# Decays of a linear recurrence's attention: which engine makes them, in which order of levels

## The diff under test

The levels run in another order, 0 (the diagonal), 128, 1, 2, 64, 4, 8, 32, 16. For m = 128, 64 and 32 no differences are made: ScalarE computes exp(±sum + bias) for each half of each block, with the middle (or its negative, which VectorE prepares in `minus`) as bias. For m = 1 the near half's decay is one, so those products are copies and only the far half is subtracted (by VectorE) and exponentiated. GpSimd makes the differences of m = 2, 4, 8 and 16. The scores of m = 64 are written as four 64x64 quarters per head into the off-diagonal quarters of the diagonal's banks, and the two are evicted together under one mask. Four pairs of banks are used. The scores of m = 1 are copied whole, those of other levels under masks.

```diff
     both[:, LEVELS] = np.eye(P)
+    both[:, LEVELS - 1] += both[:, LEVELS]
...
+    levels = [0, P, 1, 2, P // 2, 4, 8, 32, 16]
+    by_bias, by_pool = (P, P // 2, 32), [2, 4, 8, 16]
+    bank_of = {0: 0, P // 2: 0, P: 1, 1: 2, 2: 3, 4: 1, 8: 2, 32: 3, 16: 1}
+    bank_free = {4: 1, 8: 2, 32: 3, 16: 5}
+    taken = [P, 1, 2, P // 2, 4, 8, 32, 16]
...
         @block.gpsimd
         def _(pool):
-            for j in range(2, steps):
-                if j >= 4:
-                    pool.wait_ge(s.scaled, j - 2)
-                differences(pool, j).then_inc(s.apart, 1)
+            for m in by_pool:
+                if at[m] >= 3:
+                    pool.wait_ge(s.scaled, at[m] - 2)
+                for d in range(2):
+                    near_apart(pool, m, d)
+                    last = far_apart(pool, m, d)
+                last.then_inc(s.apart, 1)
 
         @block.scalar
         def _(act):
-            for j in range(1, steps):
-                if j == 1:
-                    act.wait_ge(s.first_apart, 1)
+            for n, m in enumerate(levels):
+                if m == 0:
+                    continue
+                if m in by_bias:
+                    if n >= 3:
+                        act.wait_ge(s.scaled, n - 2)
+                    act.wait_ge(s.middles, 1)
+                    for d in range(2):
+                        for h in range(HG_HEADS):
+                            for block_at in range(0, SEQ, 2 * m):
+                                mid = block_at + (m - 1 if d == 0 else m)
+                                c = first_middle[m] + block_at // (2 * m)
+                                for side in range(2):
+                                    cols = slice(block_at + side * m, block_at + (side + 1) * m)
+                                    near = side == d
+                                    last = act.activation(dif[:, n % 3, d, h, cols], bc[:, d, h, cols], ACT.Exp, scale=-1.0 if near else 1.0,
+                                                          bias=bc[:, d, h, mid:mid + 1] if near else minus[:, d, h, c:c + 1])
+                    last.then_inc(s.decayed, 1)
+                elif m == 1:
+                    act.wait_ge(s.neighbours, 1)
+                    for d in range(2):
+                        part = halves(dif[:, n % 3, d, :, :], m, 1 - d)
+                        last = act.activation(part, part, ACT.Exp)
+                    last.then_inc(s.decayed, 1)
                 else:
-                    act.wait_ge(s.apart, j - 1)
-                act.activation(dif[:, j % 3, :, :, :], dif[:, j % 3, :, :, :], ACT.Exp).then_inc(s.decayed, 1)
+                    act.wait_ge(s.apart, by_pool.index(m) + 1)
+                    act.activation(dif[:, n % 3, :, :, :], dif[:, n % 3, :, :, :], ACT.Exp).then_inc(s.decayed, 1)
...
-            differences(dve, 1).then_inc(s.first_apart, 1)
+            for m in by_bias:
+                for d in range(2):
+                    c = first_middle[m]
+                    last = dve.tensor_scalar(minus[:, d, :, c:c + SEQ // (2 * m)].unsqueeze(3), middle(d, m), -1.0, None, ALU.mult)
+            last.then_inc(s.middles, 1)
+            for d in range(2):
+                last = far_apart(dve, 1, d)
+            last.then_inc(s.neighbours, 1)
             factors(0)
-            for j in range(1, steps):
-                factors(j)
-                take(j - 1)
-            take(steps - 1)
+            for n in range(1, NS):
+                factors(n)
+                if levels[n - 1] != 0:
+                    take(levels[n - 1])
+            take(levels[NS - 1])
...
+                        bank = k.bank[2 * bank_of[m] + i]
+                        if m == P // 2:
+                            for side in range(2):
+                                keys = slice(side * m, (side + 1) * m)
+                                last = pe.matmul(bank[keys, h * P + (1 - side) * m:h * P + (2 - side) * m], kh[:, n % 2, h, i * P + side * m:i * P + (side + 1) * m],
+                                                 qh[:, n % 2, h, i * P + (1 - side) * m:i * P + (2 - side) * m], start=True, stop=True)
```

More of the change, by code:

```diff
@@ L794, in hgrn_attention @@
 def hgrn_attention(k, q, key, bc, att):
-    with ExitStack() as es, stage(k, "attend", "first_apart apart decayed scaled scored took") as (block, s):
+    levels = [0, P, 1, 2, P // 2, 4, 8, 32, 16]
[3 more added lines that the diff above has]
+    taken = [P, 1, 2, P // 2, 4, 8, 32, 16]
+    NS = len(levels)
+    at = {m: n for n, m in enumerate(levels)}
+    with ExitStack() as es, stage(k, "attend", "middles neighbours apart decayed scaled scored took") as (block, s):
         dif = sbuf(k, es, "dif", [P, 3, 2, HG_HEADS, SEQ])
@@ L802, in hgrn_attention @@
         qh = sbuf(k, es, "qh", [P, 2, HG_HEADS, SEQ])
-        steps = LEVELS + 2
+        minus = sbuf(k, es, "minus", [P, 2, HG_HEADS, 7])
         shape = lambda m: [P, HG_HEADS, SEQ // (2 * m), m]
[L806 to L815, removed]
+        first_middle = {P: 0, P // 2: 1, 32: 3}
@@ new lines, in middle, with far_apart, near_apart @@
+        def middle(d, m):
+            b = bc[:, d, :, :]
+            return halves(b, m, 0)[:, :, :, m - 1:m] if d == 0 else halves(b, m, 1)[:, :, :, 0:1]
+        def far_apart(eng, m, d):
+            far = 1 - d
+            return eng.tensor_tensor(halves(dif[:, at[m] % 3, d, :, :], m, far), halves(bc[:, d, :, :], m, far), middle(d, m).broadcast_to(shape(m)), ALU.subtract)
+        def near_apart(eng, m, d):
+            return eng.tensor_tensor(halves(dif[:, at[m] % 3, d, :, :], m, d), middle(d, m).broadcast_to(shape(m)), halves(bc[:, d, :, :], m, d), ALU.subtract)
@@ L833, in _, with factors @@
         @block.vector
         def _(dve):
[L835 to L839, removed]
+            def factors(n):
+                m = levels[n]
+                if n >= 2:
+                    dve.wait_ge(s.scored, n - 1)
+                ks, qs = kh[:, n % 2, :, :], qh[:, n % 2, :, :]
+                if m == 0:
                     dve.tensor_tensor(ks, key[:, 0, :, :], key[:, 1, :, :], ALU.add)
@@ L842, in factors @@
                     return
[L843 to L848, removed]
@@ L849, in factors @@
-                dve.tensor_tensor(halves(qs, m, 0), halves(q, m, 0), halves(back, m, 0), ALU.mult).then_inc(s.scaled, 1)
-            def take(j):
-                dve.wait_ge(s.scored, j + 1)
+                dve.wait_ge(s.decayed, n)
+                for d in range(2):
+                    if m == 1:
+                        dve.tensor_copy(halves(ks, m, d), halves(key[:, d, :, :], m, d))
+                    else:
+                        dve.tensor_tensor(halves(ks, m, d), halves(key[:, d, :, :], m, d), halves(dif[:, n % 3, d, :, :], m, d), ALU.mult)
@@ L853, in take @@
+                for d in range(2):
+                    last = dve.tensor_tensor(halves(qs, m, 1 - d), halves(q, m, 1 - d), halves(dif[:, n % 3, d, :, :], m, 1 - d), ALU.mult)
+                last.then_inc(s.scaled, 1)
+            def take(m):
+                dve.wait_ge(s.scored, at[m] + 1)
                 for i in range(2):
-                    data = k.bank[2 * (j % 2) + i][:, :].rearrange("p (h t) -> p h t", h=HG_HEADS)
+                    data = k.bank[2 * bank_of[m] + i][:, :].rearrange("p (h t) -> p h t", h=HG_HEADS)
@@ L855, in take @@
                     own = att[:, i, :, i * P:(i + 1) * P]
-                    if j == 0:
+                    if m == P:
+                        last = dve.tensor_copy(att[:, i, :, (1 - i) * P:(2 - i) * P], data)
+                    elif m == 1:
                         last = dve.tensor_copy(own, data)
-                    elif j == steps - 1:
-                        last = dve.tensor_copy(att[:, i, :, (1 - i) * P:(2 - i) * P], data)
                     else:
-                        mask = k.both[:, j - 1, :].unsqueeze(1).broadcast_to([P, HG_HEADS, P])
+                        mask = k.both[:, m.bit_length() - 1, :].unsqueeze(1).broadcast_to([P, HG_HEADS, P])
@@ L862, in take @@
                         last = dve.copy_predicated(own, mask, data)
                 last.then_inc(s.took, 1)
-                dve.wait_ge(s.took, j + 1)
-            differences(dve, 1).then_inc(s.first_apart, 1)
-            factors(0)
-            for j in range(1, steps):
-                factors(j)
-                take(j - 1)
-            take(steps - 1)
+                dve.wait_ge(s.took, taken.index(m) + 1)
+            for m in by_bias:
+                for d in range(2):
+                    c = first_middle[m]
+                    last = dve.tensor_scalar(minus[:, d, :, c:c + SEQ // (2 * m)].unsqueeze(3), middle(d, m), -1.0, None, ALU.mult)
@@ L874, in _ @@
+            last.then_inc(s.middles, 1)
+            for d in range(2):
+                last = far_apart(dve, 1, d)
+            last.then_inc(s.neighbours, 1)
+            factors(0)
+            for n in range(1, NS):
[3 more added lines that the diff above has]
```

(15 more changed lines are left out.)

## The program it belongs to

```python
b = jnp.cumsum(logf, axis=2)
diff = b[:, :, :, None] - b[:, :, None, :]
decay = jnp.where(mask, jnp.exp(jnp.where(mask, diff, 0.0)), 0.0)
att = jnp.einsum('bnthk,bntshk,bnshk->bnhts', q, decay, k)
o_intra = jnp.einsum('bnhts,bnshv->bnthv', att, v)
```

## Baseline

| what | us |
|---|---|
| time, median of 3 runs | 4797.47 (4792.95 to 4807.65) |
| the profiled execution's own time | 4795.78 |
| its span in the profile | 4793.9 |
| PE, DVE, ACT, POOL busy | 3998.1, 3021.0, 1904.1, 1046.5 |
| first `attend` stage, 361.06 to 417.04 us | 55.98 |
| in it: DVE, POOL, PE, ACT busy | 54.67, 37.43, 28.22, 15.18 |
| second `attend` stage, 448.11 to 504.46 us | 56.35 |
| third `attend` stage, 2177.86 to 2234.12 us | 56.26 |

### One profiled run, no edit

The page is one execution under the profiler, slowest core; times in us unless marked ns, Lnnn a source line. Parts: engine busy times, 40 slices in busy tenths (PEclk is TensorE's granted clock), DMA queues, the critical chain, the costliest instruction groups (busy, mean ns, idle before and its releaser), DMA issues. The chain is left out here.

```text
span 4793.9 us, 57677 instructions
## 1 busy us (share of the span) xinstructions
PE 3998.1 (83%) x20705; PEld 2891.5 (60%) x20705; DVE 3021.0 (63%) x6086; ACT 1904.1 (40%) x4163; POOL 1046.5 (22%) x950
## 2 busy tenths in 40 slices
PE   7894797777777777796877777799989999999999
PEld 3684673223232222385732322689979988898899
DVE  7567556676666666567666665556566573565564
ACT  7532323333333333442433333455434453444553
POOL 0006214444444444104144443000010003000000
PEclk9997899999999999997999999999999998999999
DMA  9420149999999999630699999325525540254254
GB/s 371 162 89 1 53 156 421 421 418 418 415 410 416 418 414 413 247 115 22 238 421 422 417 418 417 106 69 169 163 84 159 159 150 1 81 167 148 73 163 137
DMA packets 205630, 1143.70 MB, mean 239 GB/s; under 512 B 23952, under 2 KB 25488, under 8 KB 106528
## 3 DMA queue, kind: packets, MB, share of 16 engines
q0 software_dynamic: 110592, 805.36, 40.7%
q1 hardware_dynamic: 94752, 334.65, 21.7%
HBM read 1138.87 MB, written 1.05 MB: 238 GB/s over the span
## 5 line engine op out<-in xcount | busy, mean ns | idle before, releaser
L1313 PE MATMUL bank<-rows,diag 128*128 128x512 f32 x2304 | 1092.3, 619 | 368.4 <-ACT diag L1372 360.7
L409 PE MATMUL bank<-x_high,w_high 128*128 128x272 f32 (+3 forms) x3560 | 1108.7, 311 | 35.0 <-DVE x_low L494 18.6
L409 PE MATMUL bank<-x_high,w_low 128*128 128x272 f32 (+3 forms) x3560 | 1090.4, 306 | 0.0
L409 PE MATMUL bank<-x_low,w_high 128*128 128x272 f32 (+3 forms) x3560 | 1087.3, 305 | 0.0
L1313 PEld LDWEIGHTS bank<-rows,diag 128*128 128x128 f32 x2304 | 427.2, 195 | 1026.7 <-ACT diag L1372 572.3
L1419 DVE CUSTOM_DVE_ANT_0 junk<-rows,hT 128x1024 f32<-128x1024 f32 x576 | 705.8, 1225 | 412.1 <-DMA rows<-in_peer_uv,expert 396.0
L436 ACT CAST w_high<-ring 128x1024 fp32r<-128x1024 f32 (+2 forms) x541 | 555.5, 1029 | 883.6 <-PE bank L409 870.7
L479 DVE TENSOR_TENSOR w_low<-ring,w_high 128x1024 fp32r<-128x1024 f32 (+2 forms) x541 | 647.8, 1199 | 366.9 <-ACT w_high L436 365.6
L1269 POOL DMA_INDIRECT rows<-in_peer_uv,expert x576 | 618.1, 1073 | 1097.6 <-PE bank L1313 801.5
L409 PEld LDWEIGHTS bank<-x_high,w_high 128*128 128x128 f32 (+1 forms) x3560 | 675.2, 190 | 79.2 <-DVE x_low L494 25.4
L409 PEld LDWEIGHTS bank<-x_low,w_high 128*128 128x128 f32 (+1 forms) x3560 | 676.2, 190 | 22.7
(11 more groups left out here) (398 smaller groups left out, 4764.9 us busy)
## 6 DMA issues: line engine op xcount, KB each, us to landing
ring<-in_w_gate_up SPq DMA_DIRECT2D x176, 512.0 KB, 3.5
ring<-in_w_mod SPq DMA_DIRECT2D x96, 512.0 KB, 5.5
ring<-in_w_in SPq DMA_DIRECT2D x64, 512.0 KB, 3.5
ring<-in_fox_w_in SPq DMA_DIRECT2D x64, 512.0 KB, 3.5
ring<-in_w_down SPq DMA_DIRECT2D x64, 512.0 KB, 3.5
ring<-in_peer_wq SPq DMA_DIRECT2D x32, 512.0 KB, 3.5
ring<-in_gdn_w_in SPq DMA_DIRECT2D x32, 512.0 KB, 4.2
ring<-in_w_down SPq DMA_DIRECT2D x32, 384.0 KB, 3.7
```

What stands on the lines that cost most here:

```text
L409: last = pe.matmul(k.bank[c % outs_banks][0:m, 0:nt], w[:, slot, cols], xx[:, t, t0:t0 + nt], start=(t == 0 and n_pass == 0), stop=(t == K ...
L1313: last = pe.matmul(k.bank[2 * (i % 2) + half][:, :], diag[:, n % 4, :], slot(n)[:, D + half * 512:D + (half + 1) * 512], start=(e == 0), s ...
```

## Forecast, written ahead of the run

It took VectorE, sharing time with GpSimd's subtractions, to bound the stage before, and the order to decide after. A stage ending at 50.6 us, called 5.2 us less, three times gave 15.6 us: 4782 us, 8 in 10 between 4764 and 4799.

## Timing with the edit

Run time stayed within half a per cent, down by 0.37%.

| what | before | after |
|---|---|---|
| time, median of 7 runs, us | 4801.39 (4792.95 to 4807.65) | 4781.66 (4769.51 to 4791.14) |
| ratio, 95% interval | | 0.9963 [0.9954, 0.9973] |
| the three `attend` stages by the timeline, us | 56.35, 56.35, 56.26 (sum 168.96) | 49.58, 49.92, 48.91 (sum 148.41) |
| the profiled execution's own time and its span | 4795.78, 4793.9 | 4791.14, 4789.3 |

The account below looks back on a forecast made before the run.

Parts of the forecast that it names:

- neither ScalarE nor VectorE would be full after: In the changed stage ScalarE works some 37 us and VectorE about 46, so the order decides.
- half of that is sharing: In the stage before, half of VectorE's busy 54.67 of 55.98 us is sharing with GpSimd's subtractions.
- done through level 8 near 25 us: In the changed stage ScalarE finishes through level 8 near 25 us, waiting there for GpSimd.
- the cost of a short exponential: On ScalarE, 16 pieces of 128 columns, 32 of 64, 64 of 32: 0.32, 0.27 and 0.24 us each.
- some 6 us: VectorE, having caught up, idles this long while ScalarE's 64 short exponentials of level 32 run to 40.5 us.
- The tail behind level 32: Products of 32 and 16 (2.5 us each), two evictions (1.3 each), last scores about 2.5: stage ends at 50.6 us.
- The other side: Shortest ScalarE pieces cost 0.35 us: level 32 takes 22.4 us, stage about 60, time 4810; chance of slower 0.10.

## Looking back

### Why the prediction was right, and which term of it was off

The main cause of the gain is that GpSimd subtracts 16 times in a stage in place of 28, and VectorE, which bounded the stage, shares its time with it less. A product of 128x512 on VectorE takes 0.68 us alone and about 1.5 us beside a subtraction of GpSimd. An estimate from the timelines, each of VectorE's durations less that of the same instruction alone, puts the sharing at 19.5 us of the first stage before and 8.2 after. Besides these 11.3 us VectorE lost 2.6 us of its own work, and it waits 7.1 us more; that makes the 6.8 us by which this stage is shorter.

With ten of the subtractions left out of the kernel before, and VectorE's instructions as they were, the stage fell from 56.3 to 47.7 us, and the sharing by the same estimate from 19.5 to 11.1 us. With the bias decays of levels 128, 64 and 32 (short exponentials of ScalarE with the middle as bias, for which nothing is subtracted) undone in the changed kernel, so that GpSimd subtracts 28 times again, the stage was 54.5 us and the kernel's ratio to before 0.9994 [0.9984, 1.0003]: the copies for neighbours, the shared eviction and the new order alone gave 1.9 us of 6.85. (2.9 us of that stage are a wait at its start for level 128's differences, which is not sharing.) With the bias decays and the new order kept, but the neighbours' level made in full and the diagonal evicted by itself, it was 52.2 us. What the order of levels and the four pairs of banks are worth by themselves was not measured.

The Trainium skill ("SBUF — State Buffer", section "Who interferes with whom") says that a VectorE instruction with two inputs in SBUF contends with a GpSimd instruction that reads it, and that one with at most one such input does not, unless it runs in one of the performance modes that use two ports. The traces agree on the first two, with products at 0.68 and 1.5 us, and an eviction from PSUM under a mask at 0.67 us in either case (1.33 for a pair). A copy within SBUF, which has one such input, was slowed (0.68 to 1.52 us for 128x1024); in which mode it ran no trace shows.

Point by point:

- The time: 4782 us was predicted, 4781.66 measured. That the two are so close is luck. By stages the gain was larger than forecast: 5.2 us each were predicted, 15.6 in all, and 6.85 each were measured, 20.6 in all. Against that, the kernel before had a median of 4801.39 us beside the changed one, 3.9 us above the 4797.47 from which the prediction subtracted. The stage after is 49.5 us on average in place of the 50.6 predicted. The subtraction was off too: 50.6 is 5.4 us less than the 55.98 taken for the stage before, not 5.2, and 5.7 less than the 56.3 that the stage takes on average.
- That VectorE and its sharing bound the stage, and neither ScalarE nor VectorE would be full after: confirmed. VectorE is busy 41 to 42 us of 49.5 and ScalarE 34.5; the prediction had 46 and 37. Its "half of that is sharing" was too much: by the estimate above it is 19.5 of 55.0 us, about a third.
- That ScalarE would be done through level 8 near 25 us and would wait there for GpSimd: level 32 began at 25.4 us, after a wait of 3.7 us for GpSimd ahead of level 8.
- The term that was mis-sized is the cost of a short exponential. The prediction had "0.32, 0.27 and 0.24 us each, about 5.1, 8.5 and 15.4 us", from a 256-column one of 0.43 us, an average over series of four with the whole length of the last one, 0.50 us, counted in; from start to start those were 0.40 us apart. Between starts they took 0.29, 0.24 and 0.21 us: 4.7, 7.6 and 13.6 us. Level 32 began 0.4 us later than forecast and took 1.8 us less, and so ended at 38.9 us and not at 40.5.
- That VectorE would idle "some 6 us" behind level 32: it idled 3.2 us. ScalarE came earlier, by the term above, and VectorE had caught up later, at 36.0 us and not, as the sum implied, near 34.5.
- The tail behind level 32 was predicted at 10.1 us and took 10.6 in the first stage, which so ended at 49.6 us, 1.0 ahead of the 50.6.
- The other side (short pieces at 0.35 us each, 4810 us) did not come: in a series even the 128-column pieces start 0.29 us apart, and those of 32 columns 0.21.

What the prediction did not see: not every level's bias decay pays. With level 32 alone given back to GpSimd the stage took 48.2 us, 1.3 less than in the changed kernel. Its 64 short exponentials cost 13.6 us of ScalarE, where VectorE waits 3.2 us for them; the four subtractions that replace them cost VectorE 2.4 us of sharing in the products of level 4. Levels 128 and 64, with 48 pieces in 12.3 us, are what the bias decays' gain comes from: 6.3 us from a stage without any bias decay (54.5) to one with these two (48.2).

### What to carry to other kernels

Where an engine is busy throughout, compare its instructions' durations with and without a neighbour at work, before cutting its own list: here ten subtractions of GpSimd were worth 8.6 us to a VectorE that kept all its instructions. Moving work to an idle engine in many small pieces pays while their sum stays off the path; count the pieces level by level by the distance of their starts, and stop at the level whose pieces become the wait. When single executions vary by more than the expected gain, read the changed stage's own length.

### What was not expected of the hardware

- An activation of 32 columns with a bias lasts 0.309 us, and the next one starts 0.212 us after it; a sum of busy times read from such a series would be 1.46 times too long.
- Subtractions of 128x512 on GpSimd took 1.04 us beside an eviction of VectorE's from PSUM and 1.5 us beside its products, while the product took 1.4 to 1.5 us for 0.68: side by side each takes some 0.5 to 0.8 us longer than alone.
- A copy of 128x1024 on VectorE took 0.68 us while GpSimd stood still and 1.52 us while it subtracted: such copies within SBUF suffer from it as products do.
